# Two-block transformer forward in split fp32: the unit products of the networks take the operand's two halves in one product of 512 columns

### Which function is being tuned?

```python
# first block, each of 2 layers (D_FF = 2816)
hf = rms_norm(h, ffn_norm[i])
h = h + (jax.nn.silu(hf @ w_gate[i]) * (hf @ w_up[i])) @ w_down[i]
g = jax.nn.sigmoid(rms_norm(h, ple_norm[i]) @ w_ple_gate[i])
h = h + g * (p[i] @ w_ple_proj[i])
# the first block's mixing: 6 heads whose q and k are joined of two parts
q = concatenate([q[..., :64], apply_rope(q[..., 64:], pos)], axis=-1)
mla_k = concatenate([kv[..., :64], broadcast(kr)], axis=-1)
# second block, each of 2 layers (FF_DIM = 4096)
hm = rmsnorm(x, mlp_norm[layer])
x = x + jnp.square(jax.nn.relu(hm @ w_up[layer])) @ w_down[layer]
```

### What was edited?

From the third block on (the fifth in the last network) a unit piece is worked by a new helper: one product of 512 columns takes the rounded weights against both parts of the operand, into the two halves of a bank; the rest of the weights by the rounded operand adds to the first half. Each half of 128 units so fills a bank of its own. VectorE adds the two halves of each bank into SBUF; in the gated networks the row factor is now multiplied by GpSimd, and the final multiply reads both operands from SBUF. The gated networks use banks 0 and 1 for every gate piece and 2 and 3 for every up piece.

Beside this: the joined heads' transposes use banks 7, 5 and 6 in place of 7 and 5, the fifth of six goes to ScalarE, and their waits change; GpSimd's sums of squares for the `ple` norms wait for the rests of the operand; the second layer's sums for the `attn` norm come one half product later; ScalarE splits a piece ahead of its squares; the residual's transposes in the last network come in blocks 2 and 3.

```diff
+def twice(name, c):
+    return c >= (4 if name == ("mlp", 1) else 2)
 # GpSimd: sums
+                if NORMS[m] in RESTS:
+                    pool.wait_ge(E["xlo"], RESTS[NORMS[m]])
 # GpSimd: scaled_units
+                    if gated and twice(name, c):
+                        n["gs"] += 1
+                        pool.wait_ge(E["ff_gs"], n["gs"])
+                        nc.gpsimd.tensor_tensor(g, g, spread.unsqueeze(1).broadcast_to([P, 2, S]), ALU.mult
+                                                ).then_inc(E["ff_g"], 1)
 # ScalarE: mlp
+                    elif twice(name, c):
+                        n["us"] += 1
+                        act.wait_ge(E["ff_us"], n["us"])
+                        act.wait_ge(E["ff_hid"], F - 1)
+                        nc.scalar.activation(gact[:, b, :], hid[:, b, :], func).then_inc(E["ff_sg"], 1)
 # ScalarE: end of the ple stage
+                split_upto(p + 4 + RH)
                 if l == 0:
                     for d in range(KD):
                         squared(after, d)
-                split_upto(p + 4 + RH)
 # VectorE: mlp
+                def sums(dst, base):
+                    for j in range(2):
+                        i = nc.vector.tensor_reduce(dst[:, S * j:S * j + S], PS[base + j][:, :].rearrange("p (w s) -> p s w", w=2),
+                                                    AX_X, ALU.add)
+                    return i
+                    if gated and twice(name, c):
+                        dve.wait_ge(E["piece_used"], ups[c] + 1)
+                        sums(gact[:, b, :], 0).then_inc(E["ff_gs"], 1)
...
+                    if not gated and twice(name, c):
+                        dve.wait_ge(E["piece_used"], ups[c] + 1)
+                        sums(hid[:, b, :], 2 * b).then_inc(E["ff_us"], 1)
                     split_upto(ups[c] + per_up + RH - 1)
+                    if gated and twice(name, c):
+                        dve.wait_ge(E["piece_used"], ups[c] + 2)
+                        sums(hid[:, b, :], 2).then_inc(E["ff_us"], 1)
...
-                    nc.vector.tensor_tensor(hid[:, b, :], gact[:, b, :], PS[2 * b + per_up - 1][:, :], ALU.mult
+                    nc.vector.tensor_tensor(hid[:, b, :], gact[:, b, :],
+                                            hid[:, b, :] if twice(name, c) else PS[2 * b + per_up - 1][:, :], ALU.mult
 # TensorE
+            def by_weights_twice(bank, x, k, w, kk, c0, start, stop):
+                c = slice(c0, c0 + P)
+                nc.tensor.matmul(bank[:, :].rearrange("p (w s) -> p w s", w=2), w[0][:, kk, c], x(slice(0, 2), k), start=start,
+                                 stop=False, skip_group_check=True)
+                return nc.tensor.matmul(bank[:, 0:S], w[1][:, kk, c], x(0, k), start=False, stop=stop, skip_group_check=True)
 # TensorE: mlp
+                            base = 2 * which if gated else 2 * b
+                            if twice(name, c) and gated and c == 2 and which:
+                                pe.wait_ge(E["ff_hid"], F)
+                            elif twice(name, c) and gated and c > 2:
+                                pe.wait_ge(E["ff_us" if which else "ff_gs"], n["gs"] + c - 2)
                             for j in range(2):
                                 for k in range(KD):
+                                    if twice(name, c):
+                                        i = by_weights_twice(PS[base + j], x, k, ws, k, j * P, k == 0, k == KD - 1)
+                                        continue
                                     i = by_weights(PS[2 * b + which], j, x, k, ws, k, j * P, k == 0, k == KD - 1)
 # TensorE: the joined heads (CAT_BANKS = (7, 7, 7, 5, 7, 6))
-                if c % 3:
-                    pe.wait_ge(E["cat_a" if c < 3 else "cat_d"], len(CATS) // 2 * l + c % 3)
+                if c in (1, 2, 4):
+                    pe.wait_ge(E["cat_a"], 4 * l + {1: 1, 2: 2, 4: 3}[c])
 # TensorE: mixing
                 row_block(p, x, PS[4], 0, 0)
-                stats(("attn", l))
+                if l == 0:
+                    stats(("attn", l))
                 row_block(p, x, PS[4], 1, P).then_inc(E["piece_used"], 1)
+                if l:
+                    stats(("attn", l))
...
                 cat(l, 3)
+                cat(l, 4)
                 pe.wait_ge(E["o_evac"], n["G"])
                 turned_pair(6)
-                cat(l, 4)
+                pe.wait_ge(E["rt_d"], 6 * l + 6)
                 cat(l, 5)
```

More of the change, by code:

```diff
@@ L163 @@
           ("mlp", 0)]
+RESTS = {("ple", 0): 37, ("ple", 1): 74}
 USES = ([(what, l) for l in range(DEPTH) for what in ("attn", "o", "ffn", "ple")]
@@ L434, in bass_two_blocks @@
             h_v sq_done acc_done st_mm ms_ready rstd_ready diag_ready r_mm R_ready y_done x_free plo phi pp_ev sg_in sg_out
-            ff_g ff_sg ff_r ff_hid ff_hi ff_lo rows_T rows_ev out_ready
+            ff_g ff_gs ff_us ff_sg ff_r ff_hid ff_hi ff_lo rows_T rows_ev out_ready
             lsq_done lrs_ready msq_done mrs_ready mtr_done
@@ L535, in bass_two_blocks @@
         CATS = [(src, dst, a) for src, dst in ((qcat, qT), (kcat, kT)) for a in range(0, MLA_H, 2)]
+        CAT_BANKS = (7, 7, 7, 5, 7, 6)
         NJ = MLA_H + DSA_H
@@ L665, in _ @@
         def _(pool):
-            n = dict(chain=0, hn=0, F=0)
+            n = dict(chain=0, hn=0, F=0, gs=0)
             def link(ins):
@@ L734, in values_apart, with scaled_units @@
                 i.then_inc(E["vd_ready"], 1)
-            def scaled_units(blocks, spreads):
-                pool.wait_ge(E["R_ready"], spreads)
+            def scaled_units(name, blocks, gated):
+                pool.wait_ge(E["R_ready"], SPREAD.index(name) + 1)
                 for c in range(blocks):
                     F = n["F"]
+                    g = gact[:, c % 2, :].rearrange("p (j s) -> p j s", j=2)
+                    if gated and twice(name, c):
[3 more added lines that the diff above has]
+                                                ).then_inc(E["ff_g"], 1)
                     pool.wait_ge(E["ff_sg"], F + 1)
-                    g = gact[:, c % 2, :].rearrange("p (j s) -> p j s", j=2)
                     nc.gpsimd.tensor_tensor(g, g, spread.unsqueeze(1).broadcast_to([P, 2, S]), ALU.mult
@@ L761, in _ @@
                 norm(("ffn", l))
-                scaled_units(FF1 // 256, SPREAD.index(("ffn", l)) + 1)
+                scaled_units(("ffn", l), FF1 // 256, True)
                 norm(("ple", l))
@@ L775, in _ @@
             norm(("mlp", 0))
-            scaled_units(FF2 // 256, SPREAD.index(("mlp", 0)) + 1)
+            scaled_units(("mlp", 0), FF2 // 256, False)
             norm(("mix", 1))
@@ L792, in _ @@
         def _(act):
-            n = dict(chain=0, split=0, tr=4, wide=0, T=0, J=0, B=0, X=0, F=0, G=0, O=0)
+            n = dict(chain=0, split=0, tr=4, wide=0, T=0, J=0, B=0, X=0, F=0, G=0, O=0, us=0)
             def link(ins):
@@ L951, in mixing @@
                 cat(l, 2)
-                used(("ukv", l))
+                cat(l, 4)
                 n["B"] += SB_H
@@ L982, in heads @@
                 rounded_pair(6)
+                used(("ukv", l))
                 exps(0)
@@ L1114, in mlp @@
                         spread_out(name, ACT.Copy if gated else ACT.Square)
-                    if name == ("mlp", 1) and c in (3, 5):
-                        act.wait_ge(E["rows_T"], (c - 1) // 2)
+                    if name == ("mlp", 1) and c in (2, 3):
+                        act.wait_ge(E["rows_T"], c - 1)
                         for j in range(2):
-                            i = nc.scalar.activation(xs[:, (c - 3) // 2, 512 * j:512 * j + 512], PS[1 + 2 * j][:, :], ACT.Copy)
+                            i = nc.scalar.activation(xs[:, c - 2, 512 * j:512 * j + 512], PS[1 + 2 * j][:, :], ACT.Copy)
                         i.then_inc(E["rows_ev"], 1)
@@ L1451, in _ @@
         def _(dve):
-            n = dict(chain=0, split=0, x=0, wide=0, T=0, J=0, B=0, X=0, F=0, G=0, O=0, R=0)
+            n = dict(chain=0, split=0, x=0, wide=0, T=0, J=0, B=0, X=0, F=0, G=0, O=0, R=0, us=0)
             def link(ins):
@@ L1525, in residual @@
                 rest(gain, use, KD - 1)
+                assert RESTS.get(use, n["x"]) == n["x"]
                 split_upto(last_piece(stage) + 1 + RH)
@@ L1730, in cat @@
                 _, dst, a = CATS[c]
-                nc.vector.tensor_copy(dst[0:QK, a:a + 2, :], PS[5][0:QK, :].rearrange("p (b s) -> p b s", b=2)
+                nc.vector.tensor_copy(dst[0:QK, a:a + 2, :], PS[CAT_BANKS[c]][0:QK, :].rearrange("p (b s) -> p b s", b=2)
                                       ).then_inc(E["cat_d"], 1)
@@ L1892, in heads @@
                 cat(l, 3)
+                cat(l, 5)
                 rest_pair(6)
-                cat(l, 4)
-                cat(l, 5)
                 logits(0)
@@ L1945, in mlp @@
                         split_upto(ups[0] + RH)
-                    if gated:
+                    if gated and twice(name, c):
```

(27 more changed lines are left out.)

### Where does the old version spend its time?

How to read it: one execution, slowest core, us unless ns; L and a number is a source line. 1 busy time by engine, 2 the same in 40 slices (tenths; PEclk the granted TensorE clock), 3 DMA queues, 4 the chain that set the end, 5 groups by cost and what they waited for, 6 DMA issues and landing times.

```text
span 1498.7 us, 24877 instructions
## 1 busy us (share of the span) xinstructions
PE 1437.3 (96%) x10516; PEld 1362.3 (91%) x10516; DVE 882.8 (59%) x1195; ACT 679.4 (45%) x982; POOL 184.4 (12%) x174
## 2 busy tenths in 40 slices
PE   7998999999889999999999999899999999999998
PEld 6997999999889889999997799799998888899997
DVE  5476655545655666555567777554557843665554
ACT  5543544344446345434445545334446642354442
POOL 2001210000110022100012200211113310020000
PEclk9999999999999899999999999999999965999999
DMA  7722255555363124766543354455554510155562
GB/s 217 209 86 84 85 197 176 190 178 196 110 165 127 57 85 141 251 202 200 173 163 132 124 169 142 141 183 201 179 169 148 169 57 29 53 191 179 172 196 82
DMA packets 164779, 225.13 MB, mean 150 GB/s; under 512 B 19081, under 2 KB 137865, under 8 KB 164668
## 3 DMA queue, kind: packets, MB, share of 16 engines
q1 hardware_dynamic: 164668, 223.55, 46.1%
HBM read 222.44 MB, written 1.09 MB: 149 GB/s over the span
## 4 chain that ended last, share of the span: by engine, by line
PE 83%; DVE 8%; issue 4%; ACT 3%; POOL 1%; DMA 0%; DVEq 0%; SPq 0%; ACTq 0%; POOLq 0%
PE ps L2490 18%; PE ps L2492 17%; PE ps L2491 17%; PE ps L2482 4%; PE ps L2483 4%; PE ps L2484 4%; PE ps L2769 2%; PE ps L2770 2%; PE ps L2771 2%; DVE xT L1504 2%; DVE w_lo L1467 2%; PE ps L3121 2%; ACT w_hi L807 1%; DVE h L1519 1%; PE ps L3003 1%
## 5 line engine op out<-in xcount | busy, mean ns | idle before, releaser
L1467 DVE TENSOR_TENSOR w_lo<-raw,w_hi 128x2048 fp32r<-128x2048 f32 (+4 forms) x206 | 471.8, 2296 | 254.0 <-ACT w_hi L807 251.7
L2490 PE MATMUL ps<-xT,w_hi 128*128 128x256 f32 x1744 | 506.9, 291 | 8.1 <-DVE w_lo L1467 6.9
L2491 PE MATMUL ps<-xT,w_hi 128*128 128x256 f32 x1744 | 497.9, 286 | 0.0
L2492 PE MATMUL ps<-xT,w_lo 128*128 128x256 f32 x1744 | 497.8, 285 | 0.0
L807 ACT ACTIVATE w_hi<-raw 128x2048 fp32r<-128x2048 f32 (+4 forms) x206 | 386.7, 1879 | 158.5 <-PE ps L2492 84.6
L2490 PEld LDWEIGHTS ps<-xT,w_hi 128*128 128x128 f32 x1744 | 339.1, 194 | 14.1 <-DVE w_lo L1467 7.5
L2491 PEld LDWEIGHTS ps<-xT,w_hi 128*128 128x128 f32 x1744 | 339.4, 195 | 0.8
L2492 PEld LDWEIGHTS ps<-xT,w_lo 128*128 128x128 f32 x1744 | 339.1, 194 | 0.0
L2490 PE MATMUL ps<-hT,w_hi 128*128 128x256 f32 x640 | 182.6, 285 | 5.4 <-DVE hT L1967 4.6
L2491 PE MATMUL ps<-hT,w_hi 128*128 128x256 f32 x640 | 182.0, 284 | 0.0
L2492 PE MATMUL ps<-hT,w_lo 128*128 128x256 f32 x640 | 182.0, 284 | 0.0
(11 more groups left out here) (336 smaller groups left out, 2043.0 us busy)
## 6 DMA issues: line engine op xcount, KB each, us to landing
raw<-in_w_up_dram SPq DMA_DIRECT2D x54, 1024.0 KB, 5.5
raw<-in_w_down_dram SPq DMA_DIRECT2D x54, 1024.0 KB, 5.0
raw<-in_w_gate_dram SPq DMA_DIRECT2D x22, 1024.0 KB, 5.4
raw<-in_w_in_dram SPq DMA_DIRECT2D x14, 1024.0 KB, 5.3
raw<-in_a_w_in_dram SPq DMA_DIRECT2D x10, 1024.0 KB, 5.1
raw<-in_w_o_dram SPq DMA_DIRECT2D x8, 1024.0 KB, 4.9
raw<-in_w_ple_gate_dram SPq DMA_DIRECT2D x8, 1024.0 KB, 4.8
raw<-in_w_out_dram SPq DMA_DIRECT2D x8, 1024.0 KB, 4.9
```

What stands on the lines that cost most here:

```text
L1467: nc.vector.tensor_tensor(w_lo[:, p % RH, 0:w], raw[:, p % RR, 0:w], w_hi[:, p % RH, 0:w].bitcast(F32), ALU.subtract).then_inc(E["lo_ready ...
L2490: nc.tensor.matmul(out_, w[0][:, kk, c], x(0, k), start=start and j == 0, stop=False, skip_group_check=True)
L2491: nc.tensor.matmul(out_, w[0][:, kk, c], x(1, k), start=False, stop=False, skip_group_check=True)
L2492: return nc.tensor.matmul(out_, w[1][:, kk, c], x(0, k), start=False, stop=stop, skip_group_check=True)
```

### How long did it take before?

| | |
|---|---|
| median of 3 runs | 1487.78 us (1483.97 to 1496.37) |
| the profiled execution's own time | 1500.52 us |
| its span | 1498.7 us |
| TensorE busy | 1437.3 us, 96% of the span, 10516 products |
| VectorE busy | 882.8 us, 59% |
| ScalarE busy | 679.4 us, 45% |
| GpSimd busy | 184.4 us, 12% |
| mean granted TensorE clock | 0.964 |

### What was predicted before the run?

The prediction took TensorE to bound the feed-forward stages, so only its pace counts. Sum: 1487.8 - 11.3 (unit products) - 3 (turned heads) + 1 (new waits) = about 1474 us, range 1465 to 1485.

### Faster or slower?

Faster: a run takes 2.6% less time than it did.

The changed kernel takes 1450.18 us (median of 6 runs, 1448.58 to 1451.8) against 1486.97 us (6 runs, 1479.48 to 1500.33): a ratio of 0.9739, 95% interval 0.9692 to 0.9787, 36.8 us less. The profiled execution took 1451.08 us, its span is 1449.3 us, and the mean granted clock is 0.989 against 0.964 before.

What follows compares the result with a forecast made beforehand.

Steps and rivals of the forecast that it cites:

- Which stretch runs at a lower clock can also move the time by several us.: Whole kernel: where the lower clock falls may shift the time by several us; given no term in the sum.
- The other moves I count as nothing.: Edits beside the unit products, their adds and the new order of the turned heads: counted as 0 us.
- The joined heads, 3 us of a wait of 5.8.: New order of the turned heads: attacks the 5.8 us TensorE waits on line 1731; given 3 us saved.
- The unit products, 11.3 us.: Feed-forward pieces: each pair takes 0.348 us in place of 0.359, a piece 5.57 for 5.75; 62 pieces save 11.3 us.
- The adds on VectorE hide, with 1 us of new waits.: Changed feed-forward blocks: VectorE's adds, 0.69 us each, should hide, with perhaps 1 us of new waits at the switch.
- The way to slower,: Adds push VectorE's weight rests late; 44 changed blocks each lose one add's wait: 30 us more, less 11, 1507 us.

### Why was the prediction wrong?

The prediction was 1474 us, 1465 to 1485, most likely within 1%; measured were 1450.18 us. The direction was right, the size 36.8 us in place of 13.8. Nearly all of the gain comes from two things that the sum held at little or nothing, and the medians make them about equal.

The first is the edits of order beside the unit products (GpSimd's wait for the rests, the joined heads, the moved sums and the moved split), some 21 us. The second lies outside what the change meant to do: it moves the later part of VectorE's program by some instructions, and a reciprocal in the last mixing, the attention of the second block's second layer, no longer starts 0.32 us late. In the traced runs TensorE spent 65 us of that stage at half clock before and 10 us after. Two one-column writes at the start of VectorE's program, which cost nothing there, separate the two:

| median, us | reciprocal late | reciprocal on time |
|---|---|---|
| edits of order as before | 1486.57; 1496.06 in a later set | 1471.69, with the two writes |
| the edits of order in, unit products as before | 1471.69, with the two writes | 1450.25 |

So the place in the program is worth 15 to 24 us in one kernel and 21 in the other, and the edits of order are worth as much. The unit products, which gave the change its name, add nothing on top of them (1450.18 against 1450.25 us).

- **"Which stretch runs at a lower clock can also move the time by several us."** This is one of the two steps that failed: the clock stood outside the sum, as a few us either way, and it was worth 15 to 24 us. The windows view of before had 60 us at a mean clock of 0.58 and 40 at 0.82 in the last mixing, some 32 us of TensorE's time in that run, and the prediction did not ask what set them off and whether an edit elsewhere could. In 13 runs of the kernel before, time times mean granted clock is 1445 to 1452 us, while the times go from 1480.5 to 1500.3: their spread is the clock's. For five of the six runs of the changed kernel the product is 1433 to 1440. By this estimate about 12 us were won at full clock and the other 25 came from less half clock, in the last mixing and at the dips of earlier stages. That 12 is close to the sum forecast is luck: two of its terms were too small and one too large.
- **"The other moves I count as nothing."** This is the other step that failed: with the joined heads they were given 3 us and are worth 21. GpSimd's wait for the rests, alone, is worth 8.1 us (1478.47 against 1486.57). Without it, GpSimd's sums of squares run into VectorE's last rests, which take 4.80 us in place of 1.7; the weight rest behind them is late, and TensorE waits 2.55 us and comes back at half clock, once in each layer. The rows for this were in the trace of before. The moved sums and the moved split were not run alone.
- **The joined heads, 3 us of a wait of 5.8.** The wait went to 0.5. With these edits alone TensorE gains 4.4 and 5.1 us at the two stages: the waits for the copies go, and so do clock dips of 3.4 and 6.8 us behind them. This term was too small by a factor of three.
- **The unit products, 11.3 us.** The mechanism, a smaller fixed part for each product, was right and the size too large by half. A pair of products, one of 512 and one of 256 columns, takes 0.353 us, not the 0.348 put together from pieces of one width, so a piece of a gated network saves 0.105 us in place of 0.18. Against the same kernel without them, the four networks with their ends are 1.5, 1.5, 1.3 and 1.3 us shorter, 5.6 in all. In time nothing of it is left, 1450.18 against 1450.25 us; in the profiled runs 4 us go back to 10 us of half clock in the last mixing. Put in alone they bring the kernel before from 1486.57 to 1461.98 us. Of these 25 us the reciprocal, on time there too, accounts for some 15 (the two writes alone give 1471.69); the 10 us left are the networks and clock dips and waits at the entries of the gate stages, which the edits of order remove as well.
- **The adds on VectorE hide, with 1 us of new waits.** Right: 0.685 us each, as estimated, VectorE busy 118 of 190 us in the gated network, TensorE all 190.
- **The way to slower,** weight rests pushed late by the adds, did not occur in the networks: no wait of TensorE in a network's middle came with them. Behind the third network, in the changed kernel and in the one with the unit products alone, TensorE waits 1.1 us for a weight rest, once; without the unit products it does not.

Open: why the reciprocal starts late at that one place of the program. The idle time in front of it is ended by nothing that the profile shows, and its place in the program (record 1343) is all that the late kernels are seen to share. The Trainium skill, page "Runtime: NRT & Kernel Launch", section "Instruction fetch mechanics", says that engines take their instructions in blocks of 256 and that crossing a block's border is mostly hidden. A border that is not quite hidden would fit, but no run here shows it: a 16 KB packet of the instruction queue starts within 3 us of the place in all eight traces, the late and the on-time ones alike.

Also open is what the late reciprocal does to the clock. The three kernels that have it late spend 31, 55 and 65 us of the last mixing at half clock, the five others 0 to 14, so the two go together. But in two of the late ones the clock falls 2 us behind the reciprocal and in the third, the one with GpSimd's wait alone, 19 us behind it; and how long it then stays is not explained.

### What carries over to other kernels?

Where a stage's mean granted clock is well below one, price the whole of it and look for the short wait in front of it; here a stage of small products lost 15 us or more by the medians, 28 in the traced run, together with a delay of a third of a microsecond, and two writes that only shift an engine's program set it and cleared it. Before a gain or a loss is put down to an edit, add a few idle instructions early in the program and see whether the time moves as much: here such a change moved it by 15 to 24 us, while the unit products came to nothing. And where several edits go in together, run them in parts: two parts that each shorten the same wait, or each clear the same stretch of half clock, do not add up. Beside that, look at where GpSimd and VectorE work at the same time on the way to the next weight piece.

### What did the runs show that was not expected?

- Two one-column writes in an engine's idle start moved the kernel by 15 to 24 us one way and 21 us the other.
- In the last mixing TensorE, recorded as busy 50.00 of 50.00 us at half clock, worked 198 products where at full clock it worked 336, busy 46.87: the busy share does not tell the two apart, the count of products does.
- Alternating products of 512 and 256 columns take 0.353 us a pair where runs of one width give 0.228 and 0.120.
- One run of the changed kernel has a mean granted clock of 0.941 in its records and took 1451.8 us, as long as runs with 0.989 and 0.992; the clock's records of a single run are not proof by themselves.
